# A token gather done in four parts, three of them inside the first two experts

## The diff under test

The gather is cut by slots instead of by channels. A first part, slots 0 to 127 for all eight channel chunks, is done ahead of the loop in two PSUM groups. The parts for slots 128 to 255, 256 to 383 and 384 to 511 run after the gate and up projections of expert 0, after those of expert 1, and after the down projection of expert 0; the transposes of the combine matrix follow after that. They use banks 6 and 7. VectorE builds the first 128 columns of `sel_s` first, then the table of starts, then the rest, and the combine matrix after its first eviction. Scratch buffers of the experts move to places that are free by then.

```diff
-        g += [("XS", l, c) for c in range(DC)] + [("WT", l, q) for q in range(2)]
+        g += [("XS", l, b) for b in range(2)]
...
-        th = h2_flat[:, 0:512].rearrange("p (b n) -> p b n", b=2)
-        sw = h2_flat[:, 512:1024].rearrange("p (b n) -> p b n", b=2)
+        th, sw = sel_t[:, 0].rearrange("p (b n) -> p b n", b=2), sel_t[:, 1].rearrange("p (b n) -> p b n", b=2)
...
 # GpSimd
-                for cc in range(DC):
-                    pool.wait_ge(XC[cc % 2], 4 * l + cc // 2 + 1)
-                    ins = pool.tensor_copy(xblk[:, 0, cc, :], xs[:, cc, 0:W])
-                ins.then_inc(s_xb, 1)
+                for c in XC:
+                    pool.wait_ge(c, 4 * l + 1)
+                pool.tensor_copy(xblk[:, 0], xs[:, :, 0:W]).then_inc(s_xb, 1)
...
+                for e in range(2, 8):
+                    if e % 2 == 0:
+                        for c in XC:
+                            pool.wait_ge(c, 4 * l + e // 2 + 1)
+                    tokens(e, e % 2, True)
 # ScalarE
+                act.wait_ge(s_Wm, TT * (l + 1))
+                tanh_gate(NE * l, 0, s_ud, s_th)
+                late_slots(1)
+                late_slots(2)
+                hidden_T(NE * l, 0, s_hd, s_hx)
+                tanh_gate(NE * l + 1, 1, s_ud, s_th)
+                late_slots(3)
+                hidden_T(NE * l + 1, 1, s_hd, s_hx)
+                act.wait_ge(s_wt, 2 * l + 1)
+                act.activation(wT[:, 0:2, :], bank[6][:, :].rearrange("p (s t) -> p s t", s=2), ACT.Copy).then_inc(s_wT, 1)
 # VectorE
+                gather_rows(0, P)
                 full_wait(dve, ("START", l))
...
+                gather_rows(P, SLOTS)
...
 # TensorE
-                for cc in range(DC):
-                    g = ("XS", l, cc)
...
-                        ins = pe.matmul(ps(g)[:, :], h2[:, t, cc, :], sel_s[:, t], start=(t == 0), stop=(t == TT - 1))
+                for b in range(2):
+                    g = ("XS", l, b)
...
+                    full_inc(gather(ps(g), b, 0), g)
+
+            def gather(dst, b, k):
+                for n in range(4):
                     for t in range(TT):
+                        ins = pe.matmul(dst[:, n * P:(n + 1) * P], h2[:, t, 4 * b + n, :], sel_s[:, t, k * P:(k + 1) * P],
+                                        start=(t == 0 and n == 0), stop=(t == TT - 1), skip_group_check=True)
+                return ins
+
+            def late_slots(l, k):
+                if k == 1:
+                    pe.wait_ge(s_S, 4 * l + 4)
+                    pe.wait_ge(s_arow, (4, ADA_BATCHES)[l])
+                for b in range(2):
+                    pe.wait_ge(XC[b], 4 * l + k)
+                    gather(bank[6 + b], b, k).then_inc(s_late, 1)
+
+            def combine_T(l):
+                pe.wait_ge(s_Wm, TT * (l + 1))
                 for q in range(2):
+                    pe.wait_ge(XC[q], 4 * l + 4)
                     for n in range(4):
                         s, t = 2 * q + n // TT, n % TT
+                        ins = pe.transpose(bank[6 + q][:, n * P:(n + 1) * P], sel_w[:, t, s * P:(s + 1) * P], ident)
+                    ins.then_inc(s_wt, 1)
...
                         gate_up(g, weights(("wg", "wu")[g], e, i, j), bank[j], xblk[:, j], (s_gd, s_ud)[g])
+                if known and e < 2:
+                    late_slots(l, e + 1)
...
                     down(weights("wd", e - 1, i, j), 1 - j, s_yd)
+                if known and e == 1:
+                    late_slots(l, 3)
                 if not known or 1 <= e < NE:
                     pe.wait_ge(s_hb, n + 1)
                     hidden_T(j, s_hd)
+                if known and e == 1:
+                    combine_T(l)
```

More of the change, by code:

```diff
@@ L293, in build @@
         xblk = part(2 * DC * W).rearrange("p (b c s) -> p b c s", b=2, c=DC)
-        th = h2_flat[:, 0:512].rearrange("p (b n) -> p b n", b=2)
-        sw = h2_flat[:, 512:1024].rearrange("p (b n) -> p b n", b=2)
-        hs = h2_flat[:, 1024:1536].rearrange("p (b n) -> p b n", b=2)
-        hx = h2_flat[:, 1536:2048].rearrange("p (b n) -> p b n", b=2)
+        th, sw = sel_t[:, 0].rearrange("p (b n) -> p b n", b=2), sel_t[:, 1].rearrange("p (b n) -> p b n", b=2)
         yb = sel_s.rearrange("p t s -> p (t s)").rearrange("p (b n) -> p b n", b=2)
-        rt = part(24 * TT * NE).rearrange("p (r n) -> p r n", r=24)
+        rt_flat = part(24 * TT * NE)
+        rt = rt_flat.rearrange("p (r n) -> p r n", r=24)
+        hs = rt_flat[:, 0:512].rearrange("p (b n) -> p b n", b=2)
+        hx = rt_flat[:, 512:1024].rearrange("p (b n) -> p b n", b=2)
         fourth_gate = [hT[:, :, :].rearrange("p c t -> p (c t)").rearrange("p (c n) -> p c n", c=DC // 2),
@@ L372, in build @@
         s_pad = sem("xs_pad_cleared")
-        s_xsa = sem("xs_even_ready")
-        s_xsv = sem("xs_odd_ready")
+        s_late = sem("late_slots_gathered")
+        s_wt = sem("combine_transposed")
+        s_xsa = sem("xs_low_chunks_ready")
+        s_xsv = sem("xs_high_chunks_ready")
         s_wT = sem("combineT_ready")
@@ L442, in released @@
             if k == "XS":
-                return [(XC[r[1] % 2], 4 * l + r[1] // 2 + 1)]
-            if k == "WT":
-                return [(s_wT, 2 * l + r[1] + 1)]
+                return [(XC[r[1]], 4 * l + 1)]
             if k == "MOE":
@@ L628, in tokens @@
                         pool.wait_ge(s_ud, e + (NE * l - 1))
-                    first = pool.value_load(tables[l][0:1, bass.ds(e, 1)] if steady else tables[l][0:1, e:e + 1],
+                    first = pool.value_load(tables[l][0:1, e:e + 1] if isinstance(e, int) else tables[l][0:1, bass.ds(e, 1)],
                                             min_val=0, max_val=SLOTS)
@@ L633, in _ @@
                 tokens(1, 1, False)
-                with pool.Fori(1, NE // 2) as i:
+                for e in range(2, 8):
[3 more added lines that the diff above has]
+                    tokens(e, e % 2, True)
+                with pool.Fori(4, NE // 2) as i:
                     for j in range(2):
@@ L797, in _, with late_slots @@
                                    ps(g)[:, :].rearrange("p (c n) -> p c n", c=4), ACT.Copy).then_inc(s_h2, 1)
-                for cc in range(0, DC, 2):
-                    g = ("XS", l, cc)
[L800 to L806, removed]
+                g = ("XS", l, 0)
+                full_wait(act, g)
+                act.activation(xs[:, 0:4, 0:P], ps(g)[:, :].rearrange("p (c s) -> p c s", c=4), ACT.Copy).then_inc(s_xsa, 1)
+                def late_slots(k):
+                    act.wait_ge(s_late, 6 * l + 2 * k - 1)
+                    act.activation(xs[:, 0:4, k * P:(k + 1) * P], bank[6][:, :].rearrange("p (c s) -> p c s", c=4),
+                                   ACT.Copy).then_inc(s_xsa, 1)
                 act.wait_ge(s_tab, l + 1)
@@ L837, in step @@
                         hidden_T(n, j, s_hd, s_hx)
-                for e in range(4):
+                act.wait_ge(s_Wm, TT * (l + 1))
[8 more added lines that the diff above has]
+                act.activation(wT[:, 0:2, :], bank[6][:, :].rearrange("p (s t) -> p s t", s=2), ACT.Copy).then_inc(s_wT, 1)
+                for e in range(2, 4):
                     step(e, e % 2)
@@ L1120, in route, with gather_rows @@
                 link(dve.tensor_reduce(rt[:, 6, 0:TT], p2(7), AX.X, ALU.add))
[L1122 to L1125, removed]
+                def gather_rows(lo, hi):
+                    for t in range(TT):
+                        link(dve.tensor_scalar(sel_t[:, t, lo:hi], iota[:, lo:hi], rt[:, 5, t:t + 1], None, ALU.is_equal))
+                        dve.scalar_tensor_tensor(sel_s[:, t, lo:hi], iota[:, lo:hi], rt[:, 6, t:t + 1], sel_t[:, t, lo:hi],
+                                                 ALU.is_equal, ALU.add).then_inc(s_S, 1)
+                gather_rows(0, P)
                 full_wait(dve, ("START", l))
@@ L1135, in route, with combine_rows @@
                 ins.then_inc(s_tab, 1)
+                gather_rows(P, SLOTS)
+            def combine_rows(l):
                 for t in range(TT):
@@ L1176, in _, with late_slots @@
                 route(l)
+                g = ("XS", l, 1)
+                full_wait(dve, g)
+                dve.tensor_copy(xs[:, 4:8, 0:P], ps(g)[:, :].rearrange("p (c s) -> p c s", c=4)).then_inc(s_xsv, 1)
+                combine_rows(l)
                 for b in BATCHES[l][2:]:
                     take_mod(b)
[L1179 to L1182, removed]
+                def late_slots(k):
+                    dve.wait_ge(s_late, 6 * l + 2 * k)
+                    dve.tensor_copy(xs[:, 4:8, k * P:(k + 1) * P],
+                                    bank[7][:, :].rearrange("p (c s) -> p c s", c=4)).then_inc(s_xsv, 1)
                 n = NE * l
                 swish(n, 0, s_th, s_sw, s_hb)
-                for e in range(1, 4):
+                late_slots(1)
+                late_slots(2)
+                swish(n + 1, 1, s_th, s_sw, s_hb)
+                late_slots(3)
```

(30 more changed lines are left out.)

## The program it belongs to

```python
for l in range(DEPTH):                      # DEPTH = 2
    x = x + gt1 * hybrid_mixer(h, ...)
    h = modulate(rms_norm(x, g_ffn[l]), sh2, sc2)
    x = x + gt2 * grouped_moe(h, w_router, w_gate[l], w_up[l], w_down[l])
# grouped_moe: softmax, best group of 8 experts, top 2 in it; then per expert e, on its tokens xb
yb = (silu(xb @ w_gate[e]) * (xb @ w_up[e])) @ w_down[e]    # 1024 -> 512 -> 1024
out = zeros.at[token].add(yb * weight)
```

## Where the time went without the edit

| | |
|---|---|
| time, median of three | 1548.81 us |
| profiled execution: span | 1551.5 us |
| profiled execution: its own time | not listed apart from the three times 1555.32, 1548.81 and 1547.25 us |
| TensorE matmul busy | 1365.1 us (88%) |
| VectorE / ScalarE / GpSimd busy | 24% / 17% / 3% |
| HBM traffic | 509.63 MB, mean 328 GB/s |
| chain that ended last | PE 51%, DMA 41%, VectorE 4%, ScalarE 2% |

### One profiled run, no edit

The page is one execution under the profiler, slowest core; times in us unless marked ns, Lnnn a source line. Parts: engine busy times, 40 slices in busy tenths (PEclk is TensorE's granted clock), DMA queues, the critical chain, the costliest instruction groups (busy, mean ns, idle before and its releaser), DMA issues.

```text
span 1551.5 us, 21056 instructions
## 1 busy us (share of the span) xinstructions
PE 1365.1 (88%) x8404; PEld 862.3 (56%) x8404; DVE 375.7 (24%) x1053; ACT 266.2 (17%) x563; POOL 48.9 (3%) x88
## 2 busy tenths in 40 slices
PE   6999999999978887788699999999998778887787
PEld 4447779765444444444475577996554444444446
DVE  1575421511101011010137742242111101011012
ACT  1334510211101000010123443021110001000011
POOL 0000000000000000000000000000000000000000
PEclk9999999999999999999899999999999999999998
DMA  9876673589999999999927564364999999999990
GB/s 358 332 275 249 230 304 132 217 321 386 423 420 424 422 421 424 419 426 419 403 98 271 217 252 165 125 260 163 368 421 422 423 420 425 422 420 424 419 390 29
DMA packets 87443, 509.63 MB, mean 328 GB/s; under 512 B 7904, under 2 KB 10720, under 8 KB 64608
## 3 DMA queue, kind: packets, MB, share of 16 engines
q1 hardware_dynamic: 84640, 506.74, 80.6%
q10 hardware_dynamic: 2752, 2.18, 0.4%
HBM read 507.81 MB, written 1.05 MB: 328 GB/s over the span
## 4 chain that ended last, share of the span: by engine, by line
PE 51%; DMA 41%; DVE 4%; ACT 2%; issue 1%; SPq 1%; ACTq 0%; DVEq 0%
DMA ring<-in_w_down_dram 40%; PE bank L1495 9%; PE bank L1477 7%; PE bank L1290 6%; PE bank L1357 6%; PE bank L1392 4%; PE bank L1373 4%; PE bank L1598 2%; PE bank L1457 2%; PE bank L1313 2%; DMA ring<-in_w_ada_dram 1%; DVE ring L916 1%; PE bank L1235 1%; PE bank L1340 1%; PE bank L1267 1%
## 5 line engine op out<-in xcount | busy, mean ns | idle before, releaser
L1477 PE MATMUL bank<-ring,work 128*64 128x256 f32 x3904 | 445.0, 382 | 96.2 <-DMA ring<-in_w_up_dram 54.4
L1477 PEld LDWEIGHTS bank<-ring,work 128*64 128x64 f32 x3904 | 284.8, 137 | 242.8 <-DMA ring<-in_w_up_dram 76.3
L1495 PE MATMUL bank<-ring,work 128*64 128x512 f32 x1024 | 233.8, 598 | 44.2 <-DMA ring<-in_w_down_dram 43.2
L1145 DVE SCALAR_TENSOR_TENSOR work<-work,bank 128x256 f32<-128x256 f32 x64 | 26.9, 421 | 568.1 <-ACT work L812 568.1
L1495 PEld LDWEIGHTS bank<-ring,work 128*64 128x64 f32 x1024 | 73.1, 136 | 163.0 <-issue 135.4
L1290 PE MATMUL bank<-ring,hT 128*128 128x512 f32 (+1 forms) x320 | 128.7, 562 | 1.3 <-ACT hT L692 1.3
L1357 PE MATMUL bank<-hT,ring 128*128 128x256 f32 x512 | 115.8, 379 | 0.0
L812 ACT ACTIVATE work<-bank 128x256 f32<-128x256 f32 x64 | 24.6, 384 | 524.1 <-PE bank L1477 524.1
L1357 PEld LDWEIGHTS bank<-hT,ring 128*128 128x128 f32 x512 | 94.9, 190 | 11.7
L1151 DVE COPY work<-bank 128x512 f32<-128x512 f32 x64 | 44.3, 692 | 233.2 <-PE bank L1495 233.2
L1290 PEld LDWEIGHTS bank<-ring,hT 128*128 128x128 f32 x320 | 61.3, 194 | 69.1 <-issue 63.3
(11 more groups left out here) (179 smaller groups left out, 993.7 us busy)
## 6 DMA issues: line engine op xcount, KB each, us to landing
ring<-in_w_down_dram SPq DMA_DIRECT2D x64, 2048.0 KB, 25.9
ring<-in_w_up_dram SPq DMA_DIRECT2D x62, 2048.0 KB, 25.9
ring<-in_w_gate_dram SPq DMA_DIRECT2D x60, 2048.0 KB, 25.8
ring<-in_w_ada_dram SPq DMA_DIRECT2D x24, 2048.0 KB, 11.4
ring<-in_w_in_dram SPq DMA_DIRECT2D x16, 2048.0 KB, 11.2
ring<-in_w_out_dram SPq DMA_DIRECT2D x4, 2048.0 KB, 16.0
ring<-in_w_pa_dram SPq DMA_DIRECT2D x2, 2048.0 KB, 13.3
ring<-in_w_pb_dram SPq DMA_DIRECT2D x2, 2048.0 KB, 10.8
```

What stands on the lines that cost most here:

```text
L1477: ins = pe.matmul(dst[64 * half:64 * half + 64, g * 256:g * 256 + 256], xb[:, cc, :], chunk(cc)[:, half * 256:half * 256 + 256], start=(cc ...
L1495: ins = pe.matmul(bank[4 + j][64 * out_half:64 * out_half + 64, :], hx[:, j, v * P + 64 * half:v * P + 64 * half + 64], wv[:, m, out_half ...
```

## A guess before measuring

Each MoE stage is bound by the weight stream, so TensorE's work up to the seventh refill counts. Gather +2.0, a longer wait (0.8 to 1.6) and transposes 0.3 give +3.1 us a layer, +6.2 in all: 1555 us, range 1548 to 1561.

## On the chip

The edit hardly moved the run time (+0.44%).

The changed kernel takes 1556.04 us (median; 1554.61 to 1560.55) against 1549.6 us for the kernel before, a ratio of 1.0044 with a 95% interval of 1.0031 to 1.0056: slower by 6.4 us. The profiled execution took 1558.22 us; its span is 1556.3 us, 4.8 us above the span of before.

The account below looks back on a forecast made before the run.

Parts of the forecast that it names:

- The seventh refill binds: MoE stage's weight ring: only TensorE's work from gather start to the seventh refill counts, 53.5 us before the change.
- the prediction's sum of issue times and loads: Layer 0 weight ring: issue time less 4.95 us a load is largest for the seventh refill, 320.6 against 316.3 for the first.
- The lead of the first refill: Start of each MoE stage: first refill about 10 us earlier, but the lead turns into a longer starved stretch.
- The sum, 3.1 us a layer: TensorE's time up to the seventh refill: dearer gather, longer wait and transposes add 3.1 us a layer, 6.2 in all.
- The gather term: MoE gather: 64 matmuls of 128 columns at 0.25 us are 16 us, for 14.05 before, +2.0.
- The wait ahead of expert 0: Ahead of the first expert: eviction, then the copy of its tokens, grows from 0.8 to about 1.6 us.
- the transposes: Transposes of the combine matrix after the late gather parts: they wait some 0.3 us for the last eviction.
- the total, 1555 us: Whole kernel: +6.2 us over two layers gives 1555 us; within 0.5% was given 0.61, slower by over 0.5% 0.30.
- The strongest way to the other side: Weight stream: sixth and seventh refills do not bind, 10 us a layer won, 1529 us; faster by over 0.5% given 0.09.

## Review

### Why the prediction was right, and the term that was mis-sized

The main cause of the 6.4 us is that the change puts 2.3 us more of TensorE's time in each layer ahead of the weight refill on which the weight stream depends, and that the earlier start of the stream is worth nothing. That gives 4.5 of the 6.4 us. The runs bear this out as follows.

- **The seventh refill binds.** The prediction said that only the time from the start of the gather to the seventh refill of the weight ring (when expert 3 has used its up weights) counts. It went from 53.5 to 55.8 us in both layers, and the stage behind it is 407.0 to 408.1 us long in each of the eight profiles. With half of the three late gather parts left out the seventh refill came 5.4 and 4.9 us earlier and the kernel took 1551.14 us, beside 1552.95 for the kernel before. With some 76 us of TensorE work added behind it in all, the kernel took 1555.8 us beside the same 1552.95. That it is the seventh and not the sixth or the eighth rests on the prediction's sum of issue times and loads alone: the three keep the same distances in every run, 7.6 us from the sixth to the seventh and 4.15 to the eighth.
- **The lead of the first refill is lost.** The prediction said that it would turn into a longer starved stretch. The first refill did come 10.1 us earlier after the start of the gather (9.35 us for 19.43), and between the fifth and the sixth the DMA share fell to 0.13, where it was 0.92 before. With the first refills held back by 14.3 us in each layer the ratio to the kernel before was 1.0025, not above the 1.0044 of the changed kernel; with all gather parts ahead of expert 0 again it was 1.0028.
- **The sum, 3.1 us a layer, was too large.** Measured are 2.3. The gather term was the mis-sized one: a matmul of 128 columns was priced at 0.25 us, the length of a row of 19 router instructions, 2.37 us, over 9.5, and took 0.232 (14.85 us / 64). The length of a row runs to the end of its last instruction, which overlaps with the next row; from the start of that row, 283.77 us, to the start of the next, 285.97, are 2.20 us, so 0.232 a matmul. So four parts cost 1.0 us more than the eight wide groups, not 2.0. The wait ahead of expert 0 grew by 1.1 us, where 0.8 was said; the transposes by 0.3, as said.
- **That the total, 1555 us, came so near is luck in part.** 4.5 us come from the part that was predicted, for 6.2. A part that was not foreseen is a pause of 1.7 to 2.0 us in TensorE's transposes ahead of layer 1's combine; it makes that stage 2.0 us longer, and less 0.6 us in layer 0 that adds 1.4. The experts' stage is 0.8 to 1.4 us shorter. These stages add up to 4.6 and 5.1 us in the two profiles. The interval of the ratio, 1.0031 to 1.0056, is 4.8 to 8.7 us, so they lie at its lower end; where the rest of the 6.4 arises, if it is more than chance, stays open, and the start of layer 0's gather alone shifts by 4.6 us between two executions of the changed kernel.

The strongest way to the other side, 1529 us by an early restart that counts in full, is ruled out for this kernel by the run with the first refills held back: a restart 14.3 us later in each layer cost nothing. A placement of the moved work behind the seventh refill was not tried.

### What to carry to other kernels

When a prefetch ring feeds a stage that is bound by the stream, look for the refill that binds: the one whose issue time, less the time of the loads ahead of it, is largest. Here work moved behind the first refill but ahead of that one gained nothing, and what it cost more by being split was paid in full. Work added behind it was free at 1.36 us an expert; the slack of TensorE there is some 3.2 us an expert, an estimate from three loads of 4.95 us against 11.6 us of TensorE's work. A second starved stretch behind the first refills, in the DMA share by window, is the sign to look for.

### What the runs showed of the hardware

- Splitting float32 matmuls from 512 to 128 columns cost little: 16 matmuls took 13.89 us at 512 columns (0.217 us for each 128) and 64 took 14.85 us at 128 (0.232 us). Each is two instructions with a weight load of its own, listed at 192 ns and overlapped: the pairs follow each other every 116 ns. The Trainium skill, page "TensorE: Matmul & The Clock Gate", section "LDWEIGHTS (loading the stationary operand)", sets a load at its columns over 1.2, so 107 ns for 128 (an estimate by the page); the spacing lies near it, and no run here tells whether the load or the matmul sets it.
- TensorE paused for 1.3 to 3.2 us inside the unrolled transposes behind the expert loop, at places that moved with the code. In layer 1's combine the pause was behind the sixth instruction in three profiles and behind the fifth with all gather parts ahead of expert 0; in layer 0's it was behind the tenth with half of the late gather; the kernel before and the one with more work in the loop had none. In all five cases an instruction queue moved a packet of 16,384 bytes about the start of the pause, and TensorE went on 1.33 to 1.41 us after the end of that packet (in the changed kernel the packet ended at 1525.41 us and TensorE went on at 1526.78). The kernel before has such a packet too, from 1521.54 to 1522.70 us, 0.5 us after its transposes began, and did not pause. So the pauses fit a wait for code, but no run moved a block of code to test it. The Trainium skill, page "Runtime: NRT & Kernel Launch", section "Instruction fetch mechanics", says that code is refilled in blocks of 16 KiB and that a taken branch to a page that is not at hand must wait for a DMA fetch of it. The trace agrees on the size, 16,384 bytes a packet; that the loop's exit is what brings the wait about is shown by no run here.
- The gather of layer 0 started at 298.36 us in one execution of the changed kernel and at 293.80 in the other. The granted clock over the first 40 us was 0.95 and 0.99 and over the next 90 us 0.94 and 0.99; from 130 to 290 us it was 1.00 in both. Two executions can so differ by 4.6 us ahead of the code that is studied, and marks that are relative to a stage's start leave that out.
- The 31 timed executions of the kernel before that ran beside the edited kernels had mean granted clocks from 0.986 to 0.994 and took 1555.89 us at the lowest and 1547.18 at the highest, about 1.1 us for each 0.001. A difference of a few microseconds between two medians is within reach of this.
